# 80 rows of one weight slot loaded through GpSimd's DMA queue, ten DMA engines at a time

### Which function is being tuned?

```python
h = rms_norm(x, ffn_norm[l])                              # x: (1, 512, 1024) float32
a, b = jnp.split(h @ w_gate_up[l], 2, axis=-1)            # 2816 columns each
x = x + (jax.nn.silu(a) * b) @ w_down[l]
return rms_norm(x, final_norm)
```

### What does the change do?

SyncE's queue loads rows 0 to 47 of slot `("b1", 1)`. The other 80 rows are loaded by GpSimd's queue in four transfers of 20 rows. Ahead of each of them stands a transfer of 6 rows of 32 bytes from `x_win` into a new tile, `turns`, that nothing reads. TensorE waits for both parts, and GpSimd waits for the four small transfers before its last root.

```diff
+UNEVEN, EVEN_ROWS, GROUP = ("b1", 1), 48, 20
...
-        stat = keep("stat", 64)
+        stat, turns = keep("stat", 64), keep("turns", 4 * 8)
...
+                if (what, i) == UNEVEN:
+                    sp.dma_start(slot_cols(what, i, 0, cols)[0:EVEN_ROWS, :], dram[what][i, 0:EVEN_ROWS, 0:cols]
+                                 ).then_inc(landing(n)[0], 16)
+                    continue
...
+            n = INDEX[UNEVEN]
+            pool.wait_ge(*slot_free(n))
+            for g, first in enumerate(range(EVEN_ROWS, P, GROUP)):
+                nc.gpsimd.dma_start(turns[0:6, g * 8:(g + 1) * 8], dram["x_win"][0:6, 0:8]).then_inc(turned_in, 16)
+                nc.gpsimd.dma_start(slot_cols(*UNEVEN, 0, PLAN[n][2])[first:first + GROUP, :],
+                                    dram[UNEVEN[0]][UNEVEN[1], first:first + GROUP, 0:PLAN[n][2]]).then_inc(uneven_in, 16)
+
             pool.wait_ge(x2_var, 1)
             nc.gpsimd.tensor_tensor(st(R2), st(VAR2), st(POWER), ALU.pow).then_inc(x2_root, 1)
+            pool.wait_ge(turned_in, 64)
...
             def wait_slot(what, i):
                 pe.wait_ge(*landing(INDEX[what, i]))
+                if (what, i) == UNEVEN:
+                    pe.wait_ge(uneven_in, 16 * len(range(EVEN_ROWS, P, GROUP)))
```

More of the change, by code:

```diff
@@ L293, in hybrid_rows @@
         CUTS = last_cuts(z)
-        row_vecs_in, out_away = sem("row_vecs_in"), sem("out_away")
+        row_vecs_in, out_away, uneven_in, turned_in = sem("row_vecs_in"), sem("out_away"), sem("uneven_in"), sem("turned_in")
         def freed(n):
```

### What does the profiler show before the change?

One profiled execution on the slowest core, in us unless ns is written; L12 is line 12 of the kernel. 1 busy time (PEld: TensorE's weight loads), 2 busy tenths in 40 slices (PEclk: granted clock), 3 DMA queues, 4 the chain that ended last, 5 costly groups with the idle time before them and its releaser, 6 DMA issues.

```text
span 238.8 us, 2415 instructions; the slowest of 8 cores (235.1 to 238.8 us)
## 1 busy us (share of the span) xinstructions
PE 197.6 (83%) x969; PEld 98.9 (41%) x969; DVE 65.6 (27%) x126; ACT 63.4 (27%) x106; POOL 22.0 (9%) x33
## 2 busy tenths in 40 slices
PE   0695799999999999999999889995688666566781
PEld 0584488365466888534453324321122222111220
DVE  1453254588189420408404311010001001000002
ACT  3555623867289220025050002300100000000001
POOL 7208970000000000000000000000000000000000
PEclk9999999999999999999999999999979999999998
DMA  6999999999999999999999999999999999999921
GB/s 203 254 281 377 320 331 343 346 328 340 347 342 336 350 339 328 355 336 325 332 351 321 336 349 333 343 343 346 335 339 335 343 342 329 332 314 342 304 82 44
DMA packets 11642, 75.69 MB, mean 317 GB/s; under 512 B 1304, under 2 KB 1432, under 8 KB 3824
## 3 DMA queue, kind: packets, MB, share of 16 engines
q1 hardware_dynamic: 11632, 75.55, 94.7%
HBM read 75.28 MB, written 0.26 MB: 316 GB/s over the span
## 4 chain that ended last, share of the span: by engine, by line
PE 47%; issue 38%; DMA 5%; POOL 4%; DVE 2%; ACT 1%; SPq 1%; POOLq 0%; DVEq 0%; ACTq 0%
PE bank L468 19%; PE bank L478 7%; DMA x_all<-in_x_rest 5%; POOL squares_sum L429 3%; PE bank L482 3%; PE bank L483 3%; PE bank L480 3%; PE bank L481 3%; PE bank L632 2%; ACT x_hi L755 1%; PE bank L651 1%; PE bank L663 1%; PE bank L675 1%; PE bank L586 1%; PE bank L601 0%
## 5 line engine op out<-in xcount | busy, mean ns | idle before, releaser
L468 PE MATMUL bank<-ring,h_t 128*64 128x512 f32 (+1 forms) x160 | 34.7, 572 | 6.3 <-DMA ring<-in_b 3.3
L468 PE MATMUL bank<-ring,win_t 128*64 128x512 f32 x128 | 28.3, 595 | 0.0
L478 PE MATMUL bank<-w_hi,x_hi 128*128 128x512 f32 x32 | 13.7, 429 | 11.7 <-DVE w_lo L903 11.7
L468 PEld LDWEIGHTS bank<-ring,h_t 128*64 128x64 f32 x160 | 10.8, 140 | 29.4 <-issue 15.0
L901 DVE TENSOR_TENSOR w_lo<-ring,w_hi 128x512 fp32r<-128x512 f32 x24 | 16.0, 691 | 8.5 <-ACT w_hi L770 8.4
L731 PE MATMUL bank<-ring,hidden_t 128*64 128x512 f32 x52 | 12.5, 601 | 6.3 <-DMA ring<-in_down 6.2
L903 DVE SCALAR_TENSOR_TENSOR w_lo<-ring,x_all,w_hi 128x512 fp32r<-128x512 f32 x16 | 11.8, 752 | 19.5 <-ACT w_hi L770 19.4
L1103 DVE SCALAR_TENSOR_TENSOR hidden<-bank,stat,silu 128x512 f32<-128x512 f32 (+1 forms) x3 | 2.1, 707 | 53.9 <-PE bank L468 53.9
L468 PEld LDWEIGHTS bank<-ring,win_t 128*64 128x64 f32 x128 | 8.8, 137 | 17.1 <-issue 17.1
L770 ACT ACTIVATE w_hi<-ring 128x512 fp32r<-128x512 f32 x24 | 14.5, 634 | 2.3 <-PE bank L483 1.5
L770 ACT ACTIVATE w_hi<-ring,x_all 128x512 fp32r<-128x512 f32 x16 | 11.3, 718 | 11.1 <-PE bank L481 7.5
(11 more groups left out here) (178 smaller groups left out, 245.0 us busy)
## 6 DMA issues: line engine op xcount, KB each, us to landing
ring<-in_gate SPq DMA_DIRECT2D x12, 1024.0 KB, 27.8
ring<-in_a SPq DMA_DIRECT2D x6, 1024.0 KB, 29.8
ring<-in_b SPq DMA_DIRECT2D x6, 1024.0 KB, 30.8
ring<-in_down SPq DMA_DIRECT2D x5, 1024.0 KB, 31.9
ring<-in_qcb SPq DMA_DIRECT2D x4, 1024.0 KB, 22.8
ring<-in_cvcc SPq DMA_DIRECT2D x4, 1024.0 KB, 24.6
ring<-in_proj SPq DMA_DIRECT2D x4, 1024.0 KB, 28.9
ring<-in_a SPq DMA_DIRECT2D x4, 768.0 KB, 33.8
```

The source lines that it names most:

```text
L468: mm = nc.tensor.matmul(banks[bank][half_rows(a), 0:width], lhs(k), slot_cols(what, k // 2, (k % 2 * 2 + a) * width, width), start=k == 0 ...
L478: nc.tensor.matmul(out, r_hi, c_hi, start=k == 0, stop=False)
```

### How fast was the old version?

| | before |
|---|---|
| time, median of 2 runs | 239.52 us (239.49 to 239.55) |
| the profiled execution's own time | 240.83 us |
| its span, slowest core (6) | 238.8 us |
| spans of the 8 cores | 235.1 to 238.8 us |
| PE, DVE, ACT, POOL busy | 83%, 27%, 27%, 9% |
| bytes moved by DMA | 75.69 MB, mean 317 GB/s |
| SyncE's queue (q1), share of 16 engines | 94.7% |
| a slot of `b`, 1,024 KB, issue to landing | 30.8 us (median) |

### Faster or slower?

The edit cost 1.6% of the run time.

| | before | after |
|---|---|---|
| time, median | 239.47 us (238.55 to 241.04, 10 runs) | 243.35 us (242.16 to 244.58, 11 runs) |
| ratio | 1 | 1.0163, 95% interval 1.0135 to 1.0191 |
| spans of the 8 cores, profiled execution | 235.1 to 238.8 us | 239.5 to 242.1 us |
| its own time | 240.83 us | 244.11 us |

A forecast was written before the change was run, and what follows sets the result against it. The prediction took the stage where the change acts as bound by DMA, with TensorE following late engines. Of an end gain of 1.0 to 1.7 us it took 1.0, forecasting 238.5 us, range 236.9 to 240.8.

The forecast's parts named there:

- The change moves bytes between engines, not their sum.: Slot's 8 KB rows: six engines get 40 KB less, ten 24 KB more; 1.7 us off six, 1.0 us onto ten.
- Some engines end late, and taking rows off them gains 1.0 to 1.7 us.: At the end, last landing moves from 232 to about 230.5 us if late engines are among the six; 1.0 taken.
- The other side: the rows go to the late engines, 240.6 us.: Transfers always start at engine 0, engines 0 to 9 take the 80 rows, late ones get 1.0 us more; chance 0.35.
- GpSimd has the time.: GpSimd is idle before 145.27 us and the slot was issued at 140.23 us, so it can issue the transfers.
- Rows that go ahead delay older slots by up to 3 us, and TensorE catches up.: Older slots land up to 3 us late; TensorE needs 1.94 us for a slot that takes about 3 to land.

### Why was the prediction wrong?

**The main cause.** The slot was cut into runs of neighbouring rows, each of which fills neighbouring partitions, and while such rows moved the packets of all transfers in flight slowed down. From 144 to 180 us the slowest core moves 340 GB/s in the kernel before and 293 in the changed one, with the engines busy all the time: 36 x 47 / 340 = 5.0 us lost, of which some 1.4 come back by 222 us. When the same numbers of rows went through the same two queues, but were taken at strides of 3 and 4, the slowest core moved 332 GB/s there, and the time was 240.34 us against 239.59 for the kernel before on that chip, where the change has 243.35 against 239.47. The choice of rows is shown to be the cause. That it works by many engines writing the same few partitions at once fits these runs, but is not seen directly, as no row names the engine of a packet.

The Trainium skill, "SBUF — State Buffer", section "Door 1: The DMA port swizzle", says that DMA bandwidth depends on how many of the 16 ports of SBUF, the core's on-chip memory, the partitions of a transfer reach, and that four neighbouring partitions share a port. An estimate from that page's table: rows 48 to 67 reach five ports, rows 0 to 47 eight, and every fourth row from 48 to 124 twelve. The traces agree in direction, 256 GB/s while four transfers of 20 neighbouring rows moved and 294 with every fourth row in each.

**"The change moves bytes between engines, not their sum."** This is the step that failed. The sum of bytes stayed, 75.69 MB, but the time per byte didn't: an 8 KB packet went from 0.38 us to 0.51 and 0.54 us on average in the two slow stretches. The prediction priced each moved row at the rate that one engine reaches at the end of the kernel, 24 GB/s, and had no term for where the rows are written. That the time stayed within 2% of the kernel before, as the prediction held most likely, is no merit of this reasoning: it forecast a gain of 1.0 us, and 3.9 us were lost.

**Some engines end late, and taking rows off them gains 1.0 to 1.7 us.** Not seen. With strided rows, and the engines loaded as in the change by its plan, the kernel was still 0.75 us slower than before, not faster. The prediction took the 4 us between the mean end of the engines (228 us) and the last landing (232 us) from core 6, the slowest. Summed in the same way from the packets of all cores, that gap was 2.0 us on average before and 2.9 us after: core 6 was the extreme, and the gap did not shrink. Which engines took the 80 rows no row of the trace shows, so this part of the plan stays open: wrong engines, or a different set of late engines in each run.

**The other side: the rows go to the late engines, 240.6 us.** Too small and of the wrong kind (and 1.0 us on top of 239.5 gives 240.5): it moves a load between engines, while the mean end of all engines moved, from 228.0 to 231.1 us over the eight cores.

**"GpSimd has the time."** This held. GpSimd's eight issues ran from 140.33 to 144.6 us, and it then waited 1.5 us for VectorE before its inverse root at 146.15 us (145.27 in the kernel before).

**Rows that go ahead delay older slots by up to 3 us, and TensorE catches up.** The delay came, but larger, and TensorE did not catch up. The slot two ahead landed 40.6 us after its issue, TensorE waited 4.65 us for it and began on it 4.7 us later than in the kernel before (172.43 against 167.71 us). It was still 3.0 us behind at its last batch, because the DMA engines themselves were late with the rest: on these two cores their mean end went from 228.0 to 232.0 us.

**How it was told apart.** Loading the slot as two runs of neighbouring rows on SyncE's queue alone, with nothing on GpSimd, took 241.19 us against 238.87 and had one stretch at 255 GB/s: neither GpSimd's queue nor uneven engines are needed for a loss. Loading as many bytes on GpSimd's queue by columns had no such stretch (335 GB/s from 144 to 180 us on the slowest core). Reading the rows from all over the slot while writing neighbouring partitions kept the stretch (264 GB/s), so the writing side makes it, as far as the rates show. Averaged over the eight cores from 144 to 180 us, the kernel before moves 340 GB/s and the change 305; with GpSimd's rows alone at a stride it is 319, with all rows at a stride 330.

**What stays open.** The kernel with the column split on GpSimd's queue still took 241.15 us against 238.87. The slowest core of its profiled run lost that time before GpSimd issued anything, and where its other runs lost theirs is not known, so the price of GpSimd's queue alone was not settled. Nor is the rest of 0.75 us with strided rows explained; its interval reaches down to nothing.

### What carries over to other kernels?

When a load has to be split over engines or queues, try rows with a stride first, so that each transfer still reaches partitions all over SBUF: that cost 0.75 us here, where runs of neighbouring rows cost 3.9. A split by columns kept the rate as well (336 GB/s on average where neighbouring rows had 305), but its kernel was still about 2 us slower than the one before, for a reason that was not found. Read the GB/s of a stretch beside the DMA share: the share was 1.00 at 341 GB/s and at 256. Before pricing an imbalance, look at all cores, as the slowest one may show a gap that the others don't have.

### What was not expected of the hardware?

- A DMA share of 1.00 with 256 GB/s and of 0.99 with 243, where 1.00 had meant 341 before: the busy share alone hid the whole loss.
- The damage goes beyond the rows that are crowded: 384 KB from SyncE's queue and 640 KB from GpSimd's, 1 MB of 75, cost 5.0 us of moving in 36 us on the slowest core and 3.7 us on the average one, as all slots in flight slowed with them.
- A lower granted clock of TensorE cost the kernel before little. On the chip where it took 238.87 us, the cores with a mean granted clock of 0.86 to 0.87 had spans of 235.7 us on average, and those above 0.96 had 235.2 us: here the DMA sets the end.
